# A hybrid decoder layer on one core: next pair prepared ahead, token mixing inside the projection, norm sums beside their producers, gathered rows from step 4 on

## What was changed

Squares are summed inside the stage that makes the rows (load, output projection, collection), the output projection adds to the residual itself, the token mixing of the 14 recurrence tiles is done by VectorE inside the input projection, the recurrence is unrolled with the next pair's copies, Gram products and masks placed inside the current pair, two waits for tables in the compression stage come later, and the steps of the gathered batches run from 4 to 126 where they ran from 0 to 126.

```diff
+LEAD = 4
+class SquareSums:
+    def square(self, act, c):
+        if c >= self.RING:
+            act.wait_ge(self.summed, c - self.RING + 1)
+        self.k.nc.scalar.activation(self.sq[:, c % self.RING, :], self.k.x[:, c, :], ACT.Square).then_inc(self.squared, 1)
+    def sum(self, pe, c):
+        pe.wait_ge(self.squared, c + 1)
+        for h in range(2):
+            mm = self.k.nc.tensor.matmul(self.k.bank(self.bank + h, TH), self.k.ones[:],
+                                         self.sq[:, c % self.RING, h * TH:(h + 1) * TH], start=c == 0, stop=c == KD - 1)
+        mm.then_inc(self.summed, 1)
...
 def load_stage(k):
+            for c in range(KD):
+                sp.dma_start(k.x[:, c, :], k.d["x"][:, c * T:(c + 1) * T]).then_inc(x_in[c], 16)
...
 def project_stage(k, weights, ntiles, rhs, dst, gates=None, shift=None):
+                todo = [(12, 13)] + [(n, n + 1) for n in range(0, 12, 2)]
+                for n in range(whole * ring, ntiles):
+                    part(n // ring, n % ring)
+                    if todo:
+                        last = shift_two(todo.pop(0))
...
 def rwkv_prepare_stage(k):
-            ch.link(nc.vector.tensor_tensor(xs[:, :, 1:T], Z[:, 0:RCOLS, 0:T - 1], Z[:, 0:RCOLS, 1:T], ALU.subtract))
-            for n in (12, 13, *range(12)):
-                ins = nc.vector.scalar_tensor_tensor(out=xs[:, n, :], in0=xs[:, n, :], scalar=k.par("mu", n),
-                                                     in1=Z[:, n, :], op0=ALU.mult, op1=ALU.add)
...
 def chunk_inverse(k, c, i, eng, which, sample, ahead):   # VectorE, between times4 and q
+        if ahead is not None:
+            copy_chunks(k, c, ahead, i + 1, eng, which)
...
 def prompt_states(k, c, t0, i, eng, which, ahead):
             if j == 0:
                 early(1)
+                if ahead is not None:
+                    v("done1")
+                    make_grams(k, c, i + 1, eng)
             v(f"x{j}")
             accumulate(nc, u, (part_of(c.ti, j), c.x)).then_inc(c.E.sem, 1)
...
             nc.vector.tensor_copy(c.u, u).then_inc(c.V.sem, 1)
+            if ahead is not None:
+                mask_grams(k, c, i + 1, eng, 0, j)
             e(f"new{j}")
...
 def experts_stage(k, h, f, us):
     for b in range(NB):
-        fetched.setdefault((2 * b * BT) // 5, []).append(b)
+        fetched.setdefault(LEAD + b * (NT - 2 - LEAD) // (NB - 1), []).append(b)
...
 def collect_stage(k, us):
+                if c >= 2:
+                    sums.sum(pe, c - 2)
...
-def add_stage(k, y):
+def output_stage(k, ring, rhs):
+            def add(n):
+                dve.wait_ge(multiplied, n + 1)
+                nc.vector.tensor_tensor(halves(k.x[:, n, :]), k.pair(2 * (n % 3)), halves(k.x[:, n, :]), ALU.add).then_inc(added, 1)
...
+                mm.then_inc(multiplied, 1)
+                if n >= 2:
+                    sums.sum(pe, n - 2)
```

More of the change, by code:

```diff
@@ L154, in halves, with __init__, root, invert @@
     return ap.rearrange("p (h t) -> p h t", h=2)
+class SquareSums:
+    RING = 3
+    def __init__(self, k, ctx, bank):
+        self.k, self.bank = k, bank
+        self.sq = k.sb(ctx, "sq", [P, self.RING, T])
+        self.squared, self.summed, self.mean, self.rooted = k.sems(ctx, "squared", "summed", "mean", "rooted")
+    def square(self, act, c):
[8 more added lines that the diff above has]
+        mm.then_inc(self.summed, 1)
+    def root(self, act):
+        act.wait_ge(self.mean, 1)
+        self.k.nc.scalar.activation(self.k.rs[:], self.k.rs[:], ACT.Sqrt).then_inc(self.rooted, 1)
+    def invert(self, dve, ch):
+        nc, rs = self.k.nc, self.k.rs
+        dve.wait_ge(self.summed, KD)
+        nc.vector.tensor_scalar(halves(rs[:]), self.k.pair(self.bank), 1.0 / D_MODEL, EPS, ALU.mult, ALU.add).then_inc(
+            self.mean, 1)
+        dve.wait_ge(self.rooted, 1)
+        ch.link(nc.vector.reciprocal(rs[:], rs[:]))
 def load_stage(k):
@@ L160, in load_stage @@
     with ExitStack() as ctx:
-        loaded, = k.sems(ctx, "loaded")
-        pairs = [(k.x, k.d["x"]), (k.params, k.d["params"]), (k.ones, k.d["ones"]), (k.blocks, k.d["blocks"]),
-                 (k.ident, k.d["ident"]), (k.gather, k.d["gather"]), (k.spread, k.d["spread"]), (k.table, k.d["page_table"])]
+        sums = SquareSums(k, ctx, 0)
+        loaded, ones_in, chain = k.sems(ctx, "loaded", "ones_in", "chain")
+        x_in = k.sems(ctx, *[f"x_in{c}" for c in range(KD)])
+        pairs = [(k.params, k.d["params"]), (k.blocks, k.d["blocks"]), (k.ident, k.d["ident"]), (k.gather, k.d["gather"]),
+                 (k.spread, k.d["spread"]), (k.table, k.d["page_table"])]
         block = ctx.enter_context(nc.Block())
@@ L170, in _ @@
             sp.wait_ge(loaded, 16 * len(pairs))
+        @block.scalar
+        def _(act):
+            for c in range(KD):
+                act.wait_ge(x_in[c], 16)
+                sums.square(act, c)
+            sums.root(act)
+        @block.tensor
+        def _(pe):
+            pe.wait_ge(ones_in, 16)
+            for c in range(KD):
+                sums.sum(pe, c)
+        @block.vector
+        def _(dve):
+            sums.invert(dve, Chain(dve, chain))
 class WeightRing:
@@ L188, in load_first, with norm_stage @@
             self.load(sp, b, b)
-def norm_stage(k, gain, hi, lo, ring=None, rs=None, again=False):
+def norm_stage(k, gain, hi, lo, ring):
     nc = k.nc
     with ExitStack() as ctx:
[L198 to L201, removed]
+        own = k.sb(ctx, "normed", [P, KD, T])
+        chain, normed, rounded = k.sems(ctx, "chain", "normed", "rounded")
         block = ctx.enter_context(nc.Block())
@@ L205, in _ @@
         def _(sp):
-            if ring is not None:
-                ring.load_first(sp)
+            ring.load_first(sp)
         @block.scalar
         def _(act):
[L211 to L215, removed]
             for c in range(KD):
                 act.wait_ge(normed, c + 1)
[L218 to L228, removed]
+                nc.scalar.activation(hi[:, c, :], own[:, c, :], ACT.Copy).then_inc(rounded, 1)
         @block.vector
@@ L287, in project_stage @@
             "gate_turned")
+        prev_in, chain = k.sems(ctx, "prev_in", "chain")
         block = ctx.enter_context(nc.Block())
@@ L307, in _, with part @@
             dve.sem_inc(parted, ring)
[L308 to L316, removed]
+            def part(i, b):
+                dve.wait_ge(arrived[b], i * 16 + 16)
+                dve.wait_ge(multiplied, i * ring + b + 1)
+                nc.vector.tensor_copy(w_hi[:, b % 2], wt[:, b]).then_inc(rounded, 1)
+                dve.wait_ge(rounded, i * ring + b + 1)
+                nc.vector.tensor_tensor(w_lo[:, b % 2], wt[:, b], w_hi[:, b % 2].bitcast(F32),
+                                        ALU.subtract).then_inc(parted, 1)
@@ new lines, in shift_two @@
+            def shift_two(n):
+                dve.wait_ge(taken, ring + max(n) + 1)
+                xs, prev = shift
+                for m in n:
+                    ch.link(nc.vector.tensor_tensor(xs[:, m, 1:T], dst[:, m, 0:T - 1], dst[:, m, 1:T], ALU.subtract))
+                    nc.vector.tensor_scalar(xs[:, m, 0:1], dst[:, m, 0:1], -1.0, None, ALU.mult)
+                    ch.link(nc.vector.tensor_tensor(xs[:, m, SEQ:T:DEC_SEQ], prev[:, m, :], dst[:, m, SEQ:T:DEC_SEQ], ALU.subtract))
+                    last = nc.vector.scalar_tensor_tensor(out=xs[:, m, :], in0=xs[:, m, :], scalar=k.par("mu", m),
+                                                          in1=dst[:, m, :], op0=ALU.mult, op1=ALU.add)
+                return last
@@ new lines, in _ @@
+            if shift is None:
+                with dve.Fori(0, ntiles // ring) as i:
+                    for b in range(ring):
+                        part(i, b)
+            else:
+                ch = Chain(dve, chain)
+                whole = RCOLS // ring + 1
+                with dve.Fori(0, whole) as i:
+                    for b in range(ring):
+                        part(i, b)
+                dve.wait_ge(prev_in, 16)
+                todo = [(12, 13)] + [(n, n + 1) for n in range(0, 12, 2)]
[3 more added lines that the diff above has]
+                        last = shift_two(todo.pop(0))
+                ch.link(last)
+                assert not todo
@@ L538, in accumulate_open, with __init__, at, copy_chunks @@
     return mm
-def chunk_inverse(k, c, t0, i, eng, which, sample):
+class Order:
+    def __init__(self, sem, names, base=0):
+        self.sem, self.names, self.base = sem, names, base
+    def at(self, name, i=0):
+        return self.base + self.names.index(f"{name}/{i}") + 1
+def copy_chunks(k, c, t0, i, eng, which):
+    nc = k.nc
+    if which == "vector":
+        for dst, src in ((c.k0, k.r.kt), (c.b0, k.r.bt), (c.h0, k.r.ht), (c.r0, k.r.rt)):
+            last = nc.vector.tensor_copy(c.chunks(dst[i % 2]), c.source(src, t0))
+        last.then_inc(c.V.sem, 1)
+    if which == "scalar":
```

(148 more changed lines are left out.)

83 lines of the change are left out of this document (33 added, 50 removed).

## The computation

```python
def layer_forward(x, p_l, pos, z_prev0, wkv0, attend, lp):
    h = rmsnorm(x, lp['attn_norm'])
    z = h @ lp['w_in']
    o_r, wkv, shift = rwkv_mix(z[..., :RWKV_COLS], z_prev0, wkv0, lp)
    ...
    x = x + merged @ lp['w_out']
    x = x + peer_ffn(rmsnorm(x, lp['ffn_norm']), lp)
    x = x + jax.nn.sigmoid(rmsnorm(x, lp['ple_norm']) @ lp['ple_w_gate']) * (p_l @ lp['ple_w_in'])

def rwkv_mix(zr, z_prev0, wkv0, lp):
    z_prev = jnp.concatenate([z_prev0[:, None, :].astype(zr.dtype), zr[:, :-1]], axis=1)
    xs = zr + (z_prev - zr) * lp['rwkv_mu']
    r, k, v, wl, al, gl = jnp.split(xs, RWKV_SPLITS, axis=-1)
    w = -jax.nn.softplus(-(lp['rwkv_w0'] + jnp.tanh(wl) @ lp['rwkv_w_up'])) - 0.5
    ...
    def step(S, inp):
        r_t, k_t, v_t, d_t, kk_t, a_t = inp
        sa = jnp.einsum('bhvk,bhk->bhv', S, kk_t)
        S = S * d_t[:, :, None, :] - sa[..., None] * (kk_t * a_t)[:, :, None, :] + v_t[..., None] * k_t[:, :, None, :]
        return S, jnp.einsum('bhvk,bhk->bhv', S, r_t)

def peer_ffn(h, lp):   # for each token and head: the 16 best of 16384 experts, e, and their gate
        act = jax.nn.gelu(jnp.einsum('td,thkd->thk', hb, lp['peer_u'][e]).astype(jnp.float32))
        return jnp.einsum('thk,thkd->td', (gate * act).astype(hb.dtype), lp['peer_v'][e])
```

## Where the time went without the edit

| | |
|---|---|
| device time, median of 3 | 2997.39 us |
| the profiled execution's own time | 2997.37 us |
| its span | 2995.6 us, 52264 instructions |
| busy: PE, PEld, DVE, ACT, POOL | 86%, 72%, 48%, 34%, 30% |
| mean granted TensorE clock | 0.924 of full speed |
| HBM read, written | 463.91 MB, 48.56 MB, 171 GB/s over the span |
| q0 (GpSimd's gathers) | 56320 packets, 167.98 MB |

### Its profile

One profiled execution on the slowest core, in us unless ns is written; L12 is line 12 of the kernel. 1 busy time (PEld: TensorE's weight loads), 2 busy tenths in 40 slices (PEclk: granted clock), 3 DMA queues, 4 the chain that ended last, 5 costly groups with the idle time before them and its releaser, 6 DMA issues. The chain is left out here.

```text
span 2995.6 us, 52264 instructions
## 1 busy us (share of the span) xinstructions
PE 2565.6 (86%) x20580; PEld 2170.9 (72%) x20580; DVE 1439.2 (48%) x3098; ACT 1027.4 (34%) x1819; POOL 890.7 (30%) x782
## 2 busy tenths in 40 slices
PE   5984787599776798699999988699999999999969
PEld 4973776388444787599999987677777777777748
DVE  3336442321654323439999955444444444444442
ACT  2112110112542120214444466544444544444431
POOL 0000000000000000001111174477777777777810
PEclk8986997799796899899999999899999999999979
DMA  2210000231301212125555644699999999999922
GB/s 102 82 41 1 9 4 24 93 116 65 112 23 43 91 56 71 36 82 187 187 184 184 190 141 170 241 341 346 349 338 350 349 354 333 339 349 342 334 100 72
DMA packets 206155, 511.49 MB, mean 171 GB/s; under 512 B 31986, under 2 KB 99058, under 8 KB 204338
## 3 DMA queue, kind: packets, MB, share of 16 engines
q1 hardware_dynamic: 149618, 340.46, 33.6%
q0 software_dynamic: 56320, 167.98, 15.5%
HBM read 463.91 MB, written 48.56 MB: 171 GB/s over the span
## 5 line engine op out<-in xcount | busy, mean ns | idle before, releaser
L2098 POOL TENSOR_TENSOR wide<-wide,sif 128x2048 f32<-128x2048 f32 (+1 forms) x10 | 51.7, 5174 | 1666.7 <-DVE wide L2214 1666.7
L2348 POOL DMA_INDIRECT dots<-dots,place x320 | 377.0, 1178 | 125.2 <-issue 97.2
L2352 POOL DMA_INDIRECT v_row<-in_peer_v,expert x320 | 358.8, 1121 | 97.6 <-issue 97.6
L2483 DVE TENSOR_TENSOR v_lo<-v_raw,v_hi 128x1024 fp32r<-128x1024 f32 x128 | 157.1, 1227 | 392.7 <-ACT v_hi L2432 392.7
L1963 PE MATMUL ps<-h_hi,u_hi 128*128 128x320 f32 x1024 | 321.1, 314 | 10.4 <-DVE u_lo L2120 10.4
L1963 PE MATMUL ps<-h_lo,u_hi 128*128 128x320 f32 x1024 | 317.2, 310 | 0.0
L1963 PE MATMUL ps<-h_hi,u_lo 128*128 128x320 f32 x1024 | 317.1, 310 | 0.0
L2374 PE MATMUL ps<-h_hi,u_hi 128*128 128x256 f32 x1024 | 299.8, 293 | 11.4 <-DVE u_lo L2478 11.4
L2374 PE MATMUL ps<-h_lo,u_hi 128*128 128x256 f32 x1024 | 291.5, 285 | 0.0
L2374 PE MATMUL ps<-h_hi,u_lo 128*128 128x256 f32 x1024 | 291.2, 284 | 0.0
L2374 PEld LDWEIGHTS ps<-h_hi,u_hi 128*128 128x128 f32 x1024 | 196.8, 192 | 86.6 <-issue 69.9
(11 more groups left out here) (469 smaller groups left out, 5240.9 us busy)
## 6 DMA issues: line engine op xcount, KB each, us to landing
u_raw<-in_peer_u SPq DMA_DIRECT2D x256, 512.0 KB
v_raw<-in_peer_v SPq DMA_DIRECT2D x128, 512.0 KB, 5.9
dots<-dots SPq DMA_DIRECT2D x128, 160.0 KB, 1.8
g<-gate_matrix SPq DMA_DIRECT2D x32, 512.0 KB, 8.8
wt<-in_w_in SPq DMA_DIRECT2D x24, 512.0 KB, 3.5
pages<-in_cmp_pages SPq DMA_DIRECT2D x64, 128.0 KB, 2.0
kv_pages<-in_sel_pages SPq DMA_DIRECT2D x64, 128.0 KB, 2.0
wt<-in_w_zg SPq DMA_DIRECT2D x16, 512.0 KB, 3.5
```

Of the source, the lines that this page charges most:

```text
L2098: nc.gpsimd.tensor_tensor(hot4, hot4, which, ALU.mult).then_inc(numbered, 1)
L2348: nc.gpsimd.indirect_dma_start(dots[:, s:s + 1], None, dots_flat, bass.IndirectOffsetOnAxis(f.place[:, s:s + 1], 0)).then_inc(d_got[s % SL ...
L2352: nc.gpsimd.indirect_dma_start(v_row(s), None, v_rows, bass.IndirectOffsetOnAxis(f.expert[:, s:s + 1], 0)).then_inc(v_got[s % SLOTS], 16)
L2483: nc.vector.tensor_tensor(v_lo[:, j % 2], v_raw[:, j % RV], v_hi[:, j % 2].bitcast(F32), ALU.subtract).then_inc(v_parted, 1)
```

## Forecast, written ahead of the run

Stages were taken to have different limits, among them TensorE in the projections and GpSimd in the second expert pass. Gains summed as 10 + 10 + 8 + 2 + 5 + 1 - 3 = 33 us, so 2964 us, range 2944 to 2980 us.

## Timing with the edit

Change in run time: -1.6%.

The changed kernel took 2952.62 us (median of 4 runs, 2944.26 to 2954.41) beside 2997.79 us for the kernel before on the same chip: a ratio of 0.9843, 95% interval [0.9821, 0.9864]. It is faster by about 45 us, and the prediction was 2964 us with a range of 2944 to 2980 us. The profiled execution took 2954.41 us.

A forecast was written before the change was run, and what follows sets the result against it.

The forecast's parts named there:

- The recurrence: Recurrence: three pairs lose copies and Gram products in front, about 5 us each; most comes back before u0; 5 us gained.
- The mixing in the projection: Input projection: 8.54 + 10.30 us of mixing leaves VectorE's preparation start; the second gate's chain then leads; about 10 us gained.
- The norm sums and the add: Sums and add run behind their producers: about 8 us gained at the load, 10 at the output projection, 2 in the collection.
- The second expert pass: GpSimd's gathers stay the limit; the later start frees the first slots later; about 3 us lost.
- The forecast's rival: GpSimd stalls some 25 us, Gram products lengthen each state chain by 5 us: 3005 us; chance of slower 0.02.
- The compression's later waits: Compression stage: its later waits gain 1 us.

## Review

### Why the prediction was right in sign and range, and where its sum was wrong

The main cause of the measured outcome: writing out the recurrence's loop of four pairs. With the old loop put back into the changed kernel, it took 2969.43 us in place of 2952.62 us, and the recurrence 176.48 us in place of 157.39 us; written out with nothing prepared ahead, the recurrence took 156.55 us. The second is the norm sums: with them alone put back the kernel took 2968.76 us, 16 us more, and 13.8 us of these lie in the three stages that sum. The rest is the mixing moved into the projection (8.7 us) and the residual add taken into the output projection (6.7 us of that stage's 9.0 us are not the sums').

The time fell into the range although the largest term was 14 us too small. The range of 36 us was wide enough for that, and a loss of 5.3 us in the prompt attention, which the forecast did not have, took some of it back; for this term the agreement is luck.

- **The recurrence was mis-sized: 5 us forecast, 19.2 us measured.** The forecast saw the change there as preparation ahead and weighed copies and Gram products against a longer way to u0. That part of it was right: written out with nothing ahead, the recurrence took 156.55 us and the kernel 2947.45 us, no more than with everything ahead. With preparation ahead, the way from a pair's last state to the next pair's first squares is 2.4 us shorter and the wait for u0 2.8 us longer. What the forecast left out is that the change also does away with the loop. In the loop TensorE stood 3.2 to 3.8 us between pairs with no releaser shown, where written out it waited 1.48 us for the copies, and the granted clock of the 10 us behind fell to 0.66 to 0.83, written out 1.00. The wait named "issue" and the clock could have been read in the trace before; the forecast read only VectorE's waits.
- **What in the loop costs is settled in part.** With the loop going round twice over two pairs, half the returns, the recurrence took 171.20 us: the pair behind a return took 43.0 us, pairs inside the body 40.9 us, written-out pairs 37.1 us. So a return costs about 2 us, and something else in the loop's form nearly 4 us a pair, part of it a granted clock of 0.83 in the 10 us behind the pair before. At a return the traces point to the supply of TensorE's instructions: in each of seven returns a transfer of 16 KB on the queue of instructions lies in TensorE's standstill, and TensorE goes on 1.86 to 2.05 us after it has landed. Inside the body, waits on register values, register addresses and a single set of operand copies differ too (written out, two sets alternate, but VectorE's copies begin 0.34 us behind the state in both). None of these was tried by itself, so the cause stays open. The Trainium skill ("Advanced Engine Details and Errata", section "Control Flow Timing") gives about 108 ns for a compare and branch. A branch of that size does not account for the standstill here: it is 3.52 us behind a return and 1.85 us inside the body of the same kernel, a difference of 1.67 us.
- **The mixing in the projection: 10 us forecast, 8.7 us measured.** VectorE's 18.84 us of mixing at the start of the preparation were off the path, and the chain through TensorE and ScalarE led as forecast: the wait for the second gate grew from 2.20 to 3.08 us. No run put the mixing back by itself. The projection and the preparation took 269.5 us together before; in five of the seven profiles of changed kernels they took 260.3 to 261.1 us, in the other two 264.2 and 264.3 us, so the gain lies between 5 and 9 us.
- **The norm sums and the add: 8, 10 and 2 us forecast; 7.3, 9.0 and 3.3 us measured.** At the load the sums hide behind the arriving tiles, which come in eight transfers now and came in one. In the output projection they do not hide: after the last tile VectorE waits 2.15 us for the sum, where it was 12.31 us, but each weight tile takes 7.34 us with a sum between and 6.24 us without. With the sums alone put back that stage is only 2.3 us longer, so most of its 9.0 us comes from the residual add of 4.96 us that is gone and from the stage's new form. The forecast named the cost of the sums in this stream but did not price it apart.
- **The second expert pass: a loss of 3 us forecast, nothing measured.** The limit was named rightly: GpSimd issues its gathers back to back, 928.1 us from first to last before and 928.3 us after. The loss did come, as one stall of 7.74 us for the first slots, but the 640 gathers themselves took 728.2 us in all in place of 735.8 us. With the old steps put back alone the kernel took 2949.34 us and the pass 923.7 us, which is no difference. The forecast's rival, a slower kernel, had put the stall at 25 us and the lengthening of each state chain by the Gram products at 5 us; the wait for u0 grew by 2.8 us.
- **The compression's later waits: 1 us forecast, 2.9 us measured.** All seven profiles of changed kernels show 186.9 to 187.8 us there, before 190.7 us; no run put them back alone.
- **A loss that the forecast had not.** The prompt attention took 122.6 us in place of 117.3 us, with unchanged code. After the change the granted clock was still 0.50 in the two 10 us stretches behind the first; before, it was 0.80 in the next stretch already. Before, and then after, the same place of the stage (PE, PEld, DVE, ACT, POOL, granted clock):

```profile
775.00:785.00 10.00, 9.49 (x49) 6.97 (x48) 6.56 (x31) 5.08 (x26) 0.00 (x0) 0.50 0.32 92
785.00:795.00 10.00, 8.42 (x54) 4.29 (x52) 8.37 (x37) 5.93 (x24) 0.00 (x0) 0.80 0.57 185
```

```profile
737.00:747.00 10.00, 9.49 (x51) 6.80 (x49) 6.61 (x32) 5.47 (x28) 0.00 (x0) 0.50 0.31 92
747.00:757.00 10.00, 10.00 (x47) 5.30 (x46) 7.79 (x33) 5.45 (x22) 0.00 (x0) 0.50 0.58 187
757.00:767.00 10.00, 10.00 (x49) 5.28 (x48) 6.96 (x27) 5.67 (x22) 0.00 (x0) 0.50 0.29 86
```

  All seven profiles of changed kernels show 122.6 to 125.2 us there, the one profile of before 117.3 us. What holds the clock down was not tried and stays open.

### What to carry to other kernels

When a change both reorders a loop's work and writes the loop out, price the two apart: read how long TensorE stands at the return, with no releaser named, and the granted clock of the stretch behind it. Work put ahead into a chain pays only where the engine is idle in that chain; here the Gram products took back at u0 (2.8 us) what they and the copies saved in front (2.4 us). Sums that follow their producers tile by tile leave only the last tile's share behind the producer. They are free where TensorE waits for its tiles, as at the load (7.5 us gained); where TensorE sets the pace they lengthen every tile, and of 8.3 us gained behind the output projection 2.3 us were left.

### What was not expected of the hardware

In a chain of small matmuls a short stop of TensorE went with a lower clock behind it: the loop's 3.77 us of standing went with a granted clock of 0.66 over the 10 us measured there, 1.85 us inside the body of the loop over two pairs with 0.83, and 1.48 us in the written-out kernel with 1.00. That the stop is what brings the clock down was not tried.

GpSimd's gathers stretch while VectorE works on its 128x1024 operands. GpSimd and then VectorE, timelines of the kernel before in the second expert pass:

```profile
2401.91 1.92 POOL L2348 DMA_INDIRECT dots<-dots,place  x1 [0.31 <-issue]
2404.13 0.94 POOL L2352 DMA_INDIRECT v_row<-in_peer_v,expert  x1 [0.30 <-issue]
2405.38 1.69 POOL L2348 DMA_INDIRECT dots<-dots,place  x1 [0.30 <-issue]
```

```profile
2401.78 1.23 DVE L2478 TENSOR_TENSOR u_lo<-u_raw,u_hi 128x1024 fp32r<-128x1024 f32 x1 [1.01 <-ACT u_hi L2425]
...
2405.02 1.23 DVE L2483 TENSOR_TENSOR v_lo<-v_raw,v_hi 128x1024 fp32r<-128x1024 f32 x1 [1.68 <-ACT v_hi L2432]
```

Both long gathers end 0.82 us after the VectorE operation that they overlap. Of 207 gathers that began between 2100 and 2400 us, the 126 that overlapped one of these two operations took 1.28 us on average, the other 81 took 0.95 us. GpSimd fills that pass, so VectorE's work there seems to cost time although VectorE is far from full; no run here moved it away. Over the eight profiles the 640 gathers took 718.6 to 735.8 us in all, and the pass's gathers 919.2 to 928.3 us from first to last. The Trainium skill ("SBUF — State Buffer", section "SBUF: two separate sides") says that VectorE and GpSimd share one pair of ports, which a VectorE operation with two inputs in SBUF, or a GpSimd operation, holds for a whole instruction. The durations agree with that.
